# A two-block transformer kernel: LayerNorm boundaries joined without a meeting, weights split ahead in fixed buffers, and the delta rule's norms computed in rows

### What is the reference?

```python
def gdn_branch(h, w_in, conv_w, a_log, dt_bias, norm_w, w_out):
    proj = h @ w_in                                   # 256 x 4112
    qkv, z, a, bt = ...
    qkv = jax.nn.silu(causal_depthwise_conv(qkv, conv_w))
    q = l2_normalize(q); k = l2_normalize(k)          # x * rsqrt(sum(x*x) + 1e-6), per head of 128
    g = -jnp.exp(a_log) * jax.nn.softplus(a + dt_bias)
    beta = jax.nn.sigmoid(bt)
    o = chunk_gated_delta_rule(q, k, v, g, beta)      # solves (I + L) sol = rhs in every chunk
    o = o * lax.rsqrt(jnp.mean(jnp.square(o), axis=-1, keepdims=True) + RMS_EPS)
    return (o * norm_w * jax.nn.silu(z)).reshape(B, S, W) @ w_out

x = layer_norm(alpha * x + gate * y, ln_g, ln_b)      # at the end of every part
h = x * (1.0 + scale) + shift                         # at the start of the next
```

### What does the change do?

At five stage boundaries (all those that `pe_turn` ends) the meeting of the engines is taken out. HI and LO for two weight items get fixed places, and ScalarE and VectorE split the next stage's first two items there while the old stage ends. The turn of x signals each of its four banks; VectorE scales banks 0 and 2 and ScalarE banks 1 and 3, and TensorE's first projection waits for h by pairs of columns instead of for all of it.

In the delta rule's projections all splits go to VectorE. The first tap of the convolution goes to ScalarE. The sums of squares are gathered in four rows of one bank (`pick`), root and reciprocal are taken on 4 x 512, and a matmul spreads them (`spread`) for the multiplication out of PSUM; there are 2 reciprocals of 4 x 512 instead of 8 of 128 x 512. The decays move from items 2 to 5 to items 9 to 13, their exponentials to items 13 and 15. In the inverse the entry is worked in four groups, the first Y is the turned first X, and the scalings of VB and KN go from GpSimd to ScalarE, inside levels 1 and 2. `norm_w` moves from z to the output's high and low parts. The diff is cut; the lines taken out stand in the functions above.

```diff
+    put("pick", np.broadcast_to(np.eye(4).reshape(1, 16), (128, 16)))
+    put("spread", np.kron(np.eye(4), np.ones(128))[np.minimum(p, 4) % 4] * (p < 4)[:, None])
...
     def pe_turn():
-        scale, turned = sg.of("ln_scaled", "x_turned")
+        scale, turned, part = sg.of("ln_scaled", "x_turned", "turned_part")
         for tb in range(2):
             pe.wait_ge(*scale.at(tb + 1))
             for c in range(8):
                 at = c % 2 * 256 + tb * 128
                 t = pe.transpose(PS[:, 4 + c // 2, at:at + 128], xs[:, tb, c * 128:(c + 1) * 128], ident)
+                if tb and c in (1, 3, 5):
+                    t.then_inc(part.up(), 1)
             t.then_inc(turned.up(), 1)
+    def turned_bank(i, q):
+        return (sg["turned_part"].sem, 3 * i + q + 1) if q < 3 else (sg["x_turned"].sem, 2 * i + 2)
...
     def act_hT(i, HH):
         sc, sh = FM[:, 0:8], FM[:, 8:16]
-        turned, h_dve, h_hi = sg.of("x_turned", "h_dve", "h_hi")
...
+        h_dve, h_hi = sg.of("h_dve", "h_hi")
+        def scaled(q):
+            act.wait_ge(*turned_bank(i, q))
+            for c in (2 * q, 2 * q + 1):
+                t = act.activation(hT[:, c, :], PS[:, 4 + q, c % 2 * 256:c % 2 * 256 + 256], ACT.Identity,
+                                   bias=sh[:, c:c + 1], scale=sc[:, c:c + 1])
+            t.then_inc(a.up(), 1)
+            return a.now()
+        def high(q, *ready):
+            act.wait_ge(*ready)
             act.copy(HH[:, 2 * q:2 * q + 2, :], hT[:, 2 * q:2 * q + 2, :]).then_inc(h_hi.up(), 1)
+        one = scaled(1)
+        high(0, *h_dve.at(1))
+        high(1, *one)
+        three = scaled(3)
+        high(2, *h_dve.at(2))
+        high(3, *three)
...
     def dve_hT(i, HH, HL):
         sc, sh = FM[:, 0:8], FM[:, 8:16]
-        turned, h_dve, h_hi, h_lo = sg.of("x_turned", "h_dve", "h_hi", "h_lo")
-        dve.wait_ge(turned.sem, 2 * (i + 1))
+        h_dve, h_hi, h_lo = sg.of("h_dve", "h_hi", "h_lo")
+        for q in (0, 2):
+            dve.wait_ge(*turned_bank(i, q))
+            for c in (2 * q, 2 * q + 1):
+                t = dve.tensor_scalar(hT[:, c, :], PS[:, 4 + q, c % 2 * 256:c % 2 * 256 + 256], sc[:, c:c + 1],
+                                      sh[:, c:c + 1], ALU.mult, ALU.add)
+            t.then_inc(h_dve.up(), 1)
         for q in range(4):
-            if q % 2 == 0:
...
             dve.wait_ge(*h_hi.at(q + 1))
             c = slice(2 * q, 2 * q + 2)
             dve.tensor_tensor(HL[:, c, :], hT[:, c, :], HH[:, c, :].bitcast(F), ALU.subtract).then_inc(h_lo.up(), 1)
+    def pe_h(c):
+        if c % 2 == 0:
+            pe.wait_ge(*sg["h_lo"].at(c // 2 + 1))
...
-        def __init__(self, ar, n=2):
-            self.HI, self.LO = ar.get("HI", 2048 * n, dt=R), ar.get("LO", 2048 * n, dt=R)
-            self.n = n
+        def __init__(self, first=0, third=None):
+            self.n, self.first = 3 if third else 2, first
+            self.slots = [(HI[:, 0:2048], LO[:, 0:2048]), (HI[:, 2048:4096], LO[:, 2048:4096]), third]
         def of(self, m):
-            s = m % self.n * 2048
-            return self.HI[:, s:s + 2048], self.LO[:, s:s + 2048]
+            return self.slots[m % self.n]
+    NEXT = ["wq0", "pin", "wq1", "min", "gin"]
+    def act_next(i, b, *slot_free):
+        split, = sg.of("split")
+        act.wait_ge(*loaded(NEXT[i], b))
+        act.wait_ge(*slot_free)
+        act.copy(HI[:, 2048 * b:2048 * b + 2048], slot_of(NEXT[i], b)).then_inc(split.up(), 1)
+    def dve_next(i, b):
+        split, = sg.of("split")
+        dve.wait_ge(split.sem, 2 * i + b + 1)
+        dve.tensor_tensor(LO[:, 2048 * b:2048 * b + 2048], slot_of(NEXT[i], b), HI[:, 2048 * b:2048 * b + 2048].bitcast(F),
+                          ALU.subtract).then_inc(read_of(NEXT[i], b), 1)
...
+        act_next(0, 0, *about_end(4))
         act_ln()
+        act_next(0, 1, *about_end(5))
     pe_about()
     dve_about()
     act_about()
     pe_turn()
-    meet()
...
-            pe.wait_ge(*read_done(keys, 0))
-            pe.wait_ge(*h_lo.at(4))
             for h in range(HEADS):
                 hi_, lo_ = sp_.of(h)
                 pe.wait_ge(*read_done(wq, h))
...
                     i = 2 * h + b
                     if i >= 4:
                         pe.wait_ge(*q_in.at(i - 3))
-                    projT3(hi_, lo_, b, HH, HL, PS[:, i % 4, 0:256]).then_inc(group.up(), 1)
+                    projT3(hi_, lo_, b, HH, HL, PS[:, i % 4, 0:256], *([pe_h] if i == 0 else [])).then_inc(group.up(), 1)
...
+        act_next(2 * layer + 1, 0, *down_d.at(127))
         act_ln()
+        act_next(2 * layer + 1, 1, *down_d.at(128))
+        dve_next(2 * layer + 1, 0)
         pe_turn()
-        meet()
...
+    rnorm = lambda k: HT[0:4, 512 * k:512 * k + 512]
+    NORM_AT = {7: 0, 8: 1, 9: 2, 10: 3, 11: 4, 12: 5, 13: 6, 14: 7}
+    DECAY_AT = {9: 0, 11: 1, 12: 2, 13: 3}
...
+            if 1 <= n < 9:
+                k, r = (n - 1) // 4, (n - 1) % 4
+                pe.wait_ge(*sq.at(n))
+                if n == 5:
+                    pe.wait_ge(*root.at(1))
+                t = mm(PS[0:4, 6, :], gc("pick")[:, 4 * r:4 * r + 4], squares_at(n - 1), r == 0, r == 3)
+                if r == 3:
+                    t.then_inc(ssum.up(), 1)
+            if n in NORM_AT:
+                k, r = NORM_AT[n] // 4, NORM_AT[n] % 4
+                i = GDN_AT["norm", NORM_AT[n]]
+                bank_free(i)
+                pe.wait_ge(*recip.at(k + 1))
+                mm(PS[:, i % 6, :], gc("spread")[0:4, 128 * r:128 * r + 128], rnorm(k), True, True).then_inc(
+                    sg.here("spread")[0].up(), 1)
...
+            if n in (13, 15):
+                act.wait_ge(*(sg["d_read"].at(2) if n == 13 else d_diff.at(1)))
+                m = slice(0, 8) if n == 13 else slice(8, 16)
+                act.activation(D[:, m, :], D[:, m, :], ACT.Exp, scale=-1.0)
+                act.activation(DT[:, m, :], DT[:, m, :], ACT.Exp)
+            if n == 15:
+                act.activation(GE, GE, ACT.Exp)
+                act.activation(EG[:, 0:8], EG[:, 0:8], ACT.Exp)
+                act.activation(EG[:, 8:16], gcm[:, 8:16], ACT.Exp).then_inc(d_exp.up(), 1)
...
-                act.copy(cvs[i % 4][:, 3:259], src).then_inc(evac.up(), 1)
...
+                act.copy(cvs[i % 4][:, 3:259], src)
+                act.activation(Y[:, i, :], src, ACT.Copy, scale=cw[:, i, 3:4]).then_inc(evac.up(), 1)
+            if n in (5, 9):
+                act.wait_ge(*ssum.at(1 if n == 5 else 2))
                 act.wait_ge(*eps_in.at(1))
-                z_ = TMP if n == 6 else LN
-                act.activation(z_[:, :], z_[:, :], ACT.Sqrt, bias=eps).then_inc(root.up(), 1)
+                act.wait_ge(*read_done("gab", 0))
+                act.activation(rnorm(n // 9), PS[0:4, 6, :], ACT.Sqrt, bias=eps[0:4, :]).then_inc(root.up(), 1)
...
-            if n + 2 < 16 and n in (0, 3, 6, 9, 12):
+            if n + 2 < 16:
...
-                dve.tensor_scalar(y, cv[:, 3:259], cw[:, i, 3:4], None, ALU.mult).then_inc(d.up(), 1)
                 for j in (2, 1):
-                    dve.wait_ge(*d.now())
+                    if j == 1:
...
+            if n in (6, 10):
+                k = n // 10
+                dve.wait_ge(*root.at(k + 1))
+                dve.reciprocal(rnorm(k), rnorm(k)).then_inc(recip.up(), 1)
+            if n in NORM_AT:
+                k = NORM_AT[n]
+                y = q16[:, k * 512:k * 512 + 512]
+                dve.wait_ge(*spread.at(k + 1))
+                dve.scalar_tensor_tensor(y, y, 128.0 ** -0.5 if k < 4 else 1.0, PS[:, GDN_AT["norm", k] % 6, :],
+                                         ALU.mult, ALU.mult).then_inc(normed.up(), 1)
...
-                z_, y = sums(k), q16[:, k * 512:k * 512 + 512]
...
     def pool_gdn():
+        pool.wait_ge(*turned_bank(4, 3))
         pool.dma_start(GC, cst_d[:, gc0:CONST_AT["gdn_end"][0]]).then_inc(fetched["gdn"], 16)
-        for n in range(16):
-            if n + 2 < 16 and n not in (0, 3, 6, 9, 12):
-                pool_lo(gd, "gin", n + 2, n + 2)
...
+        for u in range(4):
+            pe.wait_ge(*x0.at(u + 1))
+            pe.wait_ge(*lt_in.at(u + 1))
+            transpose4(4 + u, lambda j: Xm[:, 4 * u + j, :]).then_inc(x0_t.up(), 1)
...
+        def y_of(u):
+            act.wait_ge(*x0_t.at(u + 1))
+            act.copy(Ym[:, 4 * u:4 * u + 4, :], b4(4 + u)).then_inc(y0.up(), 1)
+        for u in range(4):
+            v_of(u)
+            lt_of(u)
+        for u in range(4):
+            k_of(u)
+        for u in range(4):
+            y_of(u)
         for li, b in enumerate(LEVELS):
             for q in range(4):
                 act.wait_ge(*xt.at(4 * li + q + 1))
...
                 else:
                     act.wait_ge(*v_t.at(4))
                 act.copy(TT[:, 4 * q:4 * q + 4, :], b4(q)).then_inc(x_in.up(), 1)
+                if li in (1, 2):
+                    act.wait_ge(*(v_in if li == 1 else k_in).at(q + 1))
```

(139 more changed lines are left out.)

157 lines of the change are left out of this document (58 added, 99 removed).

### Where does the old version spend its time?

One profiled execution on the slowest core, in us unless ns is written; L12 is line 12 of the kernel. 1 busy time (PEld: TensorE's weight loads), 2 busy tenths in 40 slices (PEclk: granted clock), 3 DMA queues, 4 the chain that ended last, 5 costly groups with the idle time before them and its releaser, 6 DMA issues.

```text
span 2811.4 us, 47803 instructions
## 1 busy us (share of the span) xinstructions
PE 2466.1 (88%) x19158; PEld 2213.9 (79%) x19158; DVE 1914.4 (68%) x3399; ACT 1303.7 (46%) x2194; POOL 520.6 (19%) x314
## 2 busy tenths in 40 slices
PE   7898787799999999878687799999999869767696
PEld 4895687699999999757687799999999659556695
DVE  3968698866666666554898766666666564556975
ACT  2326435754455454433437654554544344345313
POOL 2430062021112121000360111121211000012310
PEclk9999899899999999989899899999999989778898
DMA  7641342366666666534333365666656435122200
GB/s 290 252 184 56 120 144 98 105 215 221 212 223 216 219 217 214 177 135 146 109 136 106 124 221 212 224 213 222 216 214 215 161 132 176 54 105 90 90 1 16
DMA packets 64363, 455.53 MB, mean 162 GB/s; under 512 B 7136, under 2 KB 7264, under 8 KB 10640
## 3 DMA queue, kind: packets, MB, share of 16 engines
q1 hardware_dynamic: 60480, 438.40, 43.8%
q0 software_dynamic: 3664, 14.09, 1.4%
HBM read 451.41 MB, written 1.05 MB: 161 GB/s over the span
## 4 chain that ended last, share of the span: by engine, by line
PE 65%; DVE 18%; ACT 10%; issue 5%; POOL 1%; PEldq 0%; DMA 0%; DVEq 0%; PEld 0%; ACTq 0%; POOLq 0%
PE PS L294 64%; ACT rows L1457 2%; ACT HI L1527 2%; DVE route L1354 1%; DVE Y L2256 1%; DVE route L1351 1%; DVE route L1361 1%; DVE LO L524 1%; DVE route L1347 1%; DVE Cl L1554 1%; DVE Y L2258 1%; DVE route L1357 1%; DVE ring L329 1%; DVE route L1394 1%; ACT HI L1211 1%
## 5 line engine op out<-in xcount | busy, mean ns | idle before, releaser
L294 PE MATMUL PS<-h_part,HI 128*128 128x256 f32 x4800 | 899.8, 288 | 57.5 <-DVE LO L524 33.0
L294 PEld LDWEIGHTS PS<-h_part,HI 128*128 128x128 f32 x4800 | 779.2, 196 | 78.7 <-issue 36.6
L294 PE MATMUL PS<-h_part,LO 128*128 128x256 f32 x2400 | 687.5, 286 | 0.0
L294 PEld LDWEIGHTS PS<-h_part,LO 128*128 128x128 f32 x2400 | 469.9, 196 | 0.0
L1483 POOL TENSOR_TENSOR TMP<-TMP,gT 128x512 f16<-128x512 f16 x192 | 227.8, 1186 | 1094.2 <-DVE TMP L1475 1094.2
L294 PE MATMUL PS<-HI,Ch 128*128 128x512 f32 x1024 | 340.9, 414 | 23.9 <-DVE Cl L1554 23.9
L1527 ACT CAST HI<-ring 128x1024 fp32r<-128x1024 f32 x256 | 267.9, 1047 | 196.3 <-PE PS L294 196.3
L1663 DVE TENSOR_TENSOR LO<-ring,HI 128x1024 fp32r<-128x1024 f32 x200 | 244.8, 1224 | 111.5 <-ACT HI L1527 106.7
L1651 DVE TENSOR_TENSOR LO<-ring,HI 128x1024 fp32r<-128x1024 f32 x200 | 245.1, 1226 | 109.6 <-ACT HI L1211 109.6
L294 PE MATMUL PS<-LO,Ch 128*128 128x512 f32 x1024 | 317.9, 392 | 0.0
L294 PE MATMUL PS<-HI,Cl 128*128 128x512 f32 x1024 | 316.6, 390 | 0.0
(11 more groups left out here) (370 smaller groups left out, 3810.6 us busy)
## 6 DMA issues: line engine op xcount, KB each, us to landing
ring<-w_uv SPq DMA_DIRECT2D x200, 1024.0 KB, 4.9
ring<-w_ada SPq DMA_DIRECT2D x40, 1024.0 KB, 5.2
ring<-w_up SPq DMA_DIRECT2D x28, 1024.0 KB, 4.9
ring<-w_down SPq DMA_DIRECT2D x28, 1024.0 KB, 4.8
ring<-w_ad SPq DMA_DIRECT2D x24, 1024.0 KB, 5.1
ring<-w_abin SPq DMA_DIRECT2D x16, 1024.0 KB, 4.9
ring<-w_wq SPq DMA_DIRECT2D x16, 1024.0 KB, 5.0
ring<-w_min SPq DMA_DIRECT2D x16, 1024.0 KB, 5.0
```

Of the source, the lines that this page charges most:

```text
L294: return pe.matmul(out, lhsT, rhs, start=start, stop=stop)
```

### How fast was the old version?

| | |
|---|---|
| time, median of 3 runs | 2812.69 us (2811.73 to 2813.64) |
| profiled execution: its time, its span | 2812.73 us, 2811.4 us |
| TensorE matmul busy | 2466.1 us (88%) |
| TensorE weight load busy | 2213.9 us (79%) |
| VectorE busy | 1914.4 us (68%) |
| ScalarE busy | 1303.7 us (46%) |
| GpSimd busy | 520.6 us (19%) |
| chain that ended last | PE 65%, DVE 18%, ACT 10%, issue 5% |

### Did it help?

The edit saved 3.1% of the run time.

The changed kernel takes 2725.11 us (median of 4 runs, 2724.43 to 2729.08) against 2813.07 us before; the ratio is 0.9691 (95% interval 0.9674 to 0.9708). The forecast was 2731 us, and 2703 to 2764 us as the range. The profiled span went from 2811.4 to 2724.0 us, 87.4 us less.

The account below looks back on a forecast made before the run. The prediction took TensorE's standstill at LayerNorm boundaries and VectorE's pace in the delta rule's projections as the bounds. Boundaries 40, projections 36 and inverse 6 us made 82 us less, so 2731 us, range 2703 to 2764.

Parts of the forecast that it names:

- Boundaries: Five stage boundaries: without the meeting, with h made by banks and first splits early, about 40 us go.
- The estimate of 8 us for what stays: Delta rule's boundary: normalization, turn and first bank keep about 8 of 15.75 us, so 7.5 us go.
- Projections: Delta rule's projections: VectorE sets the pace; with its load changed, 135 us instead of 170.80, 36 less.
- The 135 us forecast for the stage: Delta rule's projections: TensorE's 104 us at full clock, some 10 for spreading matmuls, and a stall at the start.
- a stall at the start: Start of the delta rule's projections: a stall included in the expected 135 us, given no size of its own.
- the reciprocals: Delta rule's projections: VectorE loses six of eight reciprocals at 3.35 us, 20 us.
- a trade: Delta rule's projections: VectorE takes nine splits at 2.28 us (20 us) from GpSimd, and stretched instructions go.
- the forecast mechanism: Delta rule's projections: VectorE, busy 132.09 of 170.80 us and stretched beside GpSimd, sets the pace, not TensorE.
- Inverse: Inverse: 8 us less in the entry, 2 given back in the levels, 6 us net.
- The entry: Inverse's entry, 35.60 us with VectorE at 31.72: worked by groups and without GpSimd beside it, 8 us less.
- ScalarE's scalings: Inverse's levels: ScalarE's new scalings give back 2 us of the entry's gain.
- The way to a slower kernel that the prediction named: ScalarE's late work holds TensorE's banks and the routing's VectorE hides the boundaries' gain: 2825 us; chance of slower 0.04.

### Why the prediction held, point by point

The forecast of 82 us less came out at 88.0, and its two large terms within 3 us, in part by luck inside them. Main cause: TensorE stands still 42.6 us less at five stage boundaries, above all because the next weights are split early (23.3 us), and the delta rule's projections take 34.1 us less, above all because VectorE there no longer waits out GpSimd (16.0 us) or takes wide reciprocals (9.9 us). With these two and the early decays put back together 22.1 of the 34.1 us come back. The inverse and what follows gave 10.3 us.

Boundaries (forecast 40 us, measured 42.6). The reasoning was that the meeting, the late splits and the late h go, and that the LayerNorm, the turn and the first bank of h stay. The estimate of 8 us for what stays at the delta rule's boundary came out at 8.92. The forecast is not the sum of its parts: 7.5 us at this boundary and 9.8 at each of the other four, where a split of 2.3 us goes too, make 46.7 and not 40. Measured were 6.84 and four times 8.94 or 8.95 us, so every boundary gave a little less than its parts said, and the unexplained rounding down brought the total near.

The parts by experiment: with the first splits alone made late again, TensorE started 4.65 us later at every boundary, 23.3 us in all. With the meeting alone put back it started 0.67 us later, 3.4 us in all. The other 15.9 us are what is left by subtraction: the order of h by banks, the start on its first pair of columns, and whatever the parts share; that was not run alone. So the word "meeting" in the change is misleading: taking it out gives little, and what gives much is work that need not wait for x.

Projections (forecast 36 us, measured 34.1). The mechanism was right in the main: VectorE held TensorE up, and without its load the stage comes down to TensorE. VectorE was put near 100 us and was 97.76. The 135 us forecast for the stage is not a sum either: TensorE's 104 us at full clock and 10 for the new matmuls make 114, and the other 21 were called a stall at the start. Measured, the stage is 125.17 us of busy TensorE and 11.5 us of gaps, 7.9 of them near the start. In four stretches the granted clock was at its lower level, 1.2 GHz (window, its length and TensorE's busy time first; the granted clock is the third number from the end):

```profile
2441.43:2446.70 5.27, 5.27 (x25) 5.27 (x26) 3.95 (x4) 4.38 (x7) 0.00 (x0) 0.50 0.45 166
2453.50:2457.00 3.50, 3.50 (x19) 3.50 (x19) 0.47 (x4) 3.44 (x6) 0.00 (x0) 0.51 0.80 272
2463.80:2474.00 10.20, 5.58 (x19) 3.88 (x20) 9.88 (x16) 5.89 (x11) 0.00 (x0) 0.50 0.62 208
2501.30:2504.70 3.40, 3.40 (x10) 1.76 (x10) 1.80 (x1) 3.37 (x4) 0.00 (x0) 0.50 0.00 0
```

The first follows the stand at the boundary, the third and the fourth begin in or right behind TensorE's two gaps, and the second begins with TensorE busy. TensorE was busy 17.75 us in them; by my estimate half of that, 8.9 us, is the price of the lower level, and 116.3 us are work at full clock. So the 21 us were 8.9 of clock and 11.5 of gaps. The forecast had no term for the clock, and the size came out by luck.

Mis-sized inside this term: the reciprocals were counted as the full 20 us that VectorE loses, and GpSimd's splits as a trade, 20 us of splits taken over for stretched instructions removed. Put back alone, the reciprocals cost 9.9 us of the stage, since TensorE's limit gives VectorE slack, while nine splits on GpSimd cost 16.0 us. GpSimd was the larger cause: beside it VectorE's other instructions took 28.1 us longer, more than the nine splits cost on VectorE (20.5). A 256-column accumulation, 0.49 us elsewhere, took 4.83 us and ended 0.28 us after GpSimd's split of 4.70 us. The Trainium skill says in "SBUF — State Buffer", section "SBUF: two separate sides", that a VectorE instruction with two inputs in SBUF and a GpSimd instruction that reads SBUF contend for a shared pair of ports, which the first to start holds for its whole instruction while the other blocks; this trace agrees.

Not in the forecast: one of TensorE's waits in the kernel before was ScalarE's. The longest waits of that stage (who waited for whom, us in total, times, longest us):

```profile
PE PS L294 <- DVE LO L524: 13.1, 1, 13.1
...
PE PS L294 <- ACT LN L2186: 11.2, 2, 9.0
...
PE PS L294 <- ACT TMP L2186: 9.9, 1, 9.9
```

The 13.1 us are the forecast mechanism: a low part on VectorE behind a reciprocal and a multiplication that took 4.61 us beside GpSimd (0.69 elsewhere). The 9.0 us went by while ScalarE took the exponentials, a root of 128 x 2048 and a split in one block, ahead of the squares that TensorE needed. In the changed kernel the exponentials come late and the root is 4 x 512 wide; TensorE's longest waits in the stage are 7.9 us, where the 9.9 were, and 2.9.

With reciprocals, GpSimd's splits and early decays all back, 11.9 us of the gain remain, though VectorE is then as busy as in the kernel before (134.00 against 132.05 us). So these 11.9 us are not VectorE's busy time. The exponentials stayed late in that run, and TensorE's waits for the same squares were 0.8 us in place of 11.2, which makes them a likely source; the first taps on ScalarE and the eight copies of sums that ScalarE no longer makes are others. None of these was undone, so this stays open. Put back alone, the late second item cost 1.9 us in this stage and the early decays nothing (0.08 us less).

Inverse (forecast 6 us, measured 10.3). Both of its terms were mis-sized. The entry was to give 8 us and gave 11.4, from 35.60 to 24.21 us, with VectorE's work there down from 31.72 to 19.14 and TensorE at a granted clock of 1.00 in place of 0.86. Beside GpSimd, VectorE's operations on 128 x 2048 had taken 4.43 and 5.69 us in the kernel before, against 2.29 undisturbed. The entry's parts were not run apart. ScalarE's scalings were to cost 2 us in the levels and cost nothing. The levels before (busy time of TensorE's matmuls and weight loads, VectorE, ScalarE, GpSimd):

```profile
2690.90:2745.00 54.10, 54.08 (x480) 53.75 (x480) 35.33 (x44) 11.70 (x20) 0.00 (x0) 1.00 0.01 1
```

ScalarE was busy 20.45 in place of 11.70 us there, but the levels took 54.1 us both times, TensorE busy in 54.08 of them. About 1.1 us were lost behind the levels.

The way to a slower kernel that the prediction named did not come: ScalarE holding TensorE up, and the routing on VectorE hiding what the boundaries give. TensorE's waits for ScalarE's results in the projections fell from 21.1 to 10.8 us, and the expert layers, whose routing is VectorE's, took 923.26 and 924.57 us before and 924.82 and 923.76 after: they kept what the boundaries gave.

### What carries over to other kernels?

At a stage boundary ask which work needs nothing from the last result; here the next weights' splits, given buffers of their own, were worth seven times what the meeting was (23.3 against 3.4 us). Before you hand work to GpSimd, look at what VectorE's instructions take beside it: here some took ten times their usual time and ended when GpSimd's ended, and the help cost 16.0 us. An engine's removed work comes off the stage only down to the next engine's limit, so compute that limit (busy time at the granted clock) before you add up removed instructions. And look for the longest single waits engine by engine: a block of work on a third engine can hold up the stage as well.

### What did the runs show of the hardware?

A reciprocal's time on VectorE did not depend on the number of rows: 3333 ns for 4 x 512 and 3345 ns for 128 x 512, about five times a multiplication of 128 x 512 (673 ns); one of 128 x 1 took 160 ns. Norms in rows save here because four groups share one instruction.

A meeting of four engines with drains, at a point where they are nearly done anyway, cost little: VectorE and ScalarE went on 0.09 us after TensorE's last transpose, and the next stage began 0.67 us later.
